# Expert products of a mixture-of-experts layer: plain float32 in four 32-column strips of TensorE instead of split products on the whole array

## The chip, the cores and the metric

The kernel runs on one core of one Trainium2 chip. The time is the device time of one execution in microseconds, the median of several runs. A core has five engines with an instruction stream each: PE (TensorE, matrix products), ACT (ScalarE), DVE (VectorE), POOL (GpSimd) and SP (SyncE, which here only issues DMA transfers). Engines wait for one another and for transfers by semaphores. Matrix products read SBUF and add up in PSUM, which has eight banks of 128 rows by 512 float32.

## The reference

One inference step of a decoder with two layers over 256 prompt rows and 8 sample rows (264 in all), D = 1024, all in float32. The first layer mixes a convolution with stick-breaking attention and has a dense feed-forward part; the second has a retention and then a mixture of experts, which is what the change touches:

```python
logits = (h @ router_w).astype(jnp.float32)
top_val, top_idx = lax.top_k(logits, TOP_K)        # TOP_K = 2 of N_EXPERTS = 8
gates = jax.nn.softmax(top_val, axis=-1)
...
for e in range(N_EXPERTS):
    y = y + combine[..., e:e + 1] * swiglu(h, w_gate[e], w_up[e], w_down[e])
```

with swiglu(h) = (silu(h @ w_gate) * (h @ w_up)) @ w_down and 3584 hidden columns per expert (D_FF_EXPERT). Every row is used by its two chosen experts alone, so 528 rows in all go through the experts.

## The kernel before

The first 700 us are the two mixers, the dense feed-forward part and the routing. The rest is a loop over items, one item being one expert with up to 128 of its rows; each expert that has more rows than fit gets further items. The rows were scattered into a table in DRAM (XS), one tile of rows per item; an item's result goes back to another (YS), and at the end the rows are gathered from there and added up with their gates. The last item's rows are not sent through DRAM but multiplied from YE with a 0/1 matrix (GT, L1266).

An item works through 42 chunks of 1 MiB: for each of seven blocks f of 512 hidden columns two chunks of w_gate (512 rows by 512 columns each), two of w_up, and two of w_down (256 rows by 1024 columns). ORDER sets the sequence: gate, gate, up, up of f, then the two of down of f - 1, which so runs one block behind. SP loads chunks in this order into a ring of seven places (RING places called ring, the rest called MORE) in load_expert (L513).

TensorE does not multiply the weights as they are. ACT copies a chunk to WH with rounding to fp32r (high_moe, L1592), DVE subtracts WH from the chunk and keeps the rest in WL (low_moe, L1688), three places each; the rows are split in the same way, XEH and XEL, and the hidden columns, ATH and ATL. mm3 (L674 to L678) is three fp32r products, high x high, high x low and low x high, that add up in the same bank:

```python
mm(out, lh, rh, start=start, stop=False)
mm(out, lh, rl, start=False, stop=False)
return mm(out, ll, rh, start=False, stop=stop)
```

In the loop PE does this for each f: hidden("gate", f) adds up eight k (128 rows of the weights each) in bank 2, hidden("up", f) in bank 3, every one of 128 rows by 512 columns. ACT takes Silu of bank 2 to SI (L1641), DVE multiplies with bank 3 to AC (L2153), PE turns AC with four transposes into bank 6 (turn_hidden, L1225), ACT and DVE copy that to ATH and ATL, and project_down adds the products with w_down in banks 4 and 5. With f = 4 PE turns the next item's rows (turn_in, L1194; XG to banks 0 and 1). At the item's end ACT copies banks 4 and 5 to YE (L1653), which SP stores with the next item (rows_out, when chunk Y_BACK is loaded); the next rows are loaded to XG with chunk X_NEXT. The first item's rows are loaded with chunk X_FIRST.

The order of the work on each engine is that of the code. SP's queue holds the weight loads and the two row transfers one behind another; each waits for its place. A load into a place waits until DVE has split the chunk seven before (s_lo); ACT's copy waits until PE is through with the chunk three before (through).

Of the kernel before, what the change touches and what calls it, by code (L numbers as in the profile page):

```python
# [34 lines left out]
H = 8  # L35
# [18 lines left out]
MRING = 7  # L54
# [3 lines left out]
FW = 512  # L58
MSTEPS = FE // FW
# [6 lines left out]
MAXI = 12  # L66
TI_N = MAXI + 1
assert MCH % MRING == 0 and MCH % WRING == 0
# [30 lines left out]
def build(nc, x_prompt, x_sample, cache_k, cache_v, cache_conv, state_ret, page_table, const, decay, param, gain_moe,  # L99
# [3 lines left out]
    with ExitStack() as ctx:  # L103
# [6 lines left out]
        ring = sb("ring", [P, RING, CW])  # L110
        WH = sb("WH", [P, WRING, CW], F32R)
        WL = sb("WL", [P, WRING, CW], F32R)
# [127 lines left out]
        MORE = region("moe", "MORE", MRING - RING, CW)  # L240
        used["moe"] = 2 * H * T + 2 * RV
        assert (MRING - RING) * CW <= used["moe"]
        HX = region("moe", "HX", NT, D)
        XG = region("moe", "XG", D)
        XEH = region("moe", "XEH", DK, P, dt=F32R)
        XEL = region("moe", "XEL", DK, P, dt=F32R)
        SI = region("moe", "SI", 2, FW)
        AC = region("moe", "AC", 2, FW)
        ATH = region("moe", "ATH", 2, FW, dt=F32R)
        ATL = region("moe", "ATL", 2, FW, dt=F32R)  # L250
        YE = region("moe", "YE", D)
        LG = region("moe", "LG", NT, E)
# [17 lines left out]
        YO = region("moe", "YO", NT, D, at=2 * H * T + 2 * RV)  # L270
# [4 lines left out]
        OM = AC[:, :, :].rearrange("p a n -> p (a n)")[:, 0:NT * P].rearrange("p (t n) -> p t n", n=P)  # L275
# [5 lines left out]
        XS = nc.dram_tensor("moe_rows_in", [TI_N * P, D], F32).ap()  # L281
        YS = nc.dram_tensor("moe_rows_out", [(MAXI + 1) * P, D], F32).ap()
# [6 lines left out]
        s_ring = [sem(f"s_ring{i}") for i in range(MRING)]  # L289
# [33 lines left out]
        s_lf = sem("s_lf"); s_lfe = sem("s_lfe"); s_lg = sem("s_lg"); s_ht2 = sem("s_ht2")  # L323
        s_hx = sem("s_hx"); s_dest = sem("s_dest"); s_rows = sem("s_rows")
        s_items = sem("s_items")
        s_xl = sem("s_xl"); s_xtp = sem("s_xtp"); s_xeh = sem("s_xeh"); s_xel = sem("s_xel"); s_mm = sem("s_mm")
        s_si = sem("s_si"); s_ac = sem("s_ac"); s_at = sem("s_at"); s_ate = sem("s_ate"); s_atl = sem("s_atl")
# [8 lines left out]
        def slot_of(q):  # L336

            return q % RING if q < C_MOE else (q - C_MOE + C_MOE % RING) % MRING

        def chunk(q):  # L340
            n = slot_of(q)
            return ring[:, n, :] if n < RING else MORE[:, n - RING, :]
# [43 lines left out]
        PLACE = {key: c for c, key in enumerate(ORDER)}  # L386
        X_FIRST = MRING + 1
        X_NEXT = 24
        Y_BACK = 12

        def down_bank(d, half):

# [1891 lines left out]
```

## Time and profile before

| | us |
|---|---|
| median of 3 runs (1692.64 to 1693.39) | 1693.28 |
| span of the profiled execution | 1691.2 |
| PE busy / weight loads / DVE / ACT / POOL | 1628.1 / 1384.8 / 1306.7 / 1059.3 / 81.3 |
| bytes moved | 492.17 MB, mean 291 GB/s |

The chain of waits goes back from the last instruction to what released each step. The rows by line say how long one instruction lasts, but products overlap in the pipeline: the step from one start to the next, in the timeline, is shorter than the duration of one. A plain float32 product is recorded as two passes, each with its own weight load.

### The profile page before, as it was taken

To read this page: it belongs to the slowest core of one execution; us is meant where nothing else is said; L and a number is where in the kernel's file an instruction comes from. 1 tells how busy PE (TensorE), PEld (TensorE's weight loads), DVE (VectorE), ACT (ScalarE), POOL (GpSimd) and SP (SyncE) were. 2 spreads that over 40 slices of the span, in tenths; PEclk is the share of its full clock that TensorE was granted. 3 is DMA by queue.
4 is the path that set the end of the run, shared out by engine and by line. 5 is a ranking of instruction groups with operands and counts; after the bars stand their busy time and mean duration, and the time that the engine had idled before them with its cause. 6 is when DMAs were issued, how large, how long until landed. Compare 5 with 4: busy or idle time off the path is not lost.

```text
span 1691.2 us, 24056 instructions
## 1 busy us (share of the span) xinstructions
PE 1628.1 (96%) x9139; PEld 1384.8 (82%) x9139; DVE 1306.7 (77%) x1150; ACT 1059.3 (63%) x937; POOL 81.3 (5%) x95
## 2 busy tenths in 40 slices
PE   7999999999998989499999999999999999999998
PEld 6966999999997889388788788788788788788885
DVE  5877566656865783688888888888888888888888
ACT  5444544434454763476876877877877877767774
POOL 2024000000011000100000000000000000000300
PEclk9989999999999999799999999999999999999999
DMA  8534399555586327499999999999999999999993
GB/s 296 185 100 128 100 328 309 193 193 190 179 286 235 107 88 270 154 373 364 350 397 362 352 393 366 357 394 359 366 389 354 374 371 355 383 376 358 382 410 119
DMA packets 237524, 492.17 MB, mean 291 GB/s; under 512 B 8765, under 2 KB 66369, under 8 KB 237200
## 3 DMA queue, kind: packets, MB, share of 16 engines
q1 hardware_dynamic: 227960, 457.09, 74.9%
q0 software_dynamic: 9504, 34.24, 5.8%
q8 instruction: 42, 0.69, 0.2%
q14 instruction: 18, 0.15, 0.0%
HBM read 463.82 MB, written 27.95 MB: 291 GB/s over the span
## 4 chain that ended last, share of the span: by engine, by line
PE 86%; ACT 5%; DVE 4%; issue 2%; DMA 1%; POOL 1%; POOLq 0%; ACTq 0%; SPq 0%; DVEq 0%
PE bank L676 26%; PE bank L677 26%; PE bank L678 26%; PE bank L823 2%; PE bank L1225 1%; ACT WH L1281 1%; DVE WL L1688 1%; ACT WH L1592 1%; PE bank L745 1%; ACT L1592 1%; PE bank L1194 1%; DVE WL L1673 1%; PE bank L865 1%; ACT moe_YE L1653 0%; PE bank L1023 0%
## 5 line engine op out<-in xcount | busy, mean ns | idle before, releaser
L1688 DVE TENSOR_TENSOR WL<-moe_MORE,WH 128x2048 fp32r<-128x2048 f32 x192 | 439.2, 2291 | 86.0 <-ACT WH L1592 84.2
L1592 ACT ACTIVATE WH<-moe_MORE 128x2048 fp32r<-128x2048 f32 x192 | 367.7, 1919 | 152.9 <-PE bank L678 152.9
L1688 DVE TENSOR_TENSOR WL<-ring,WH 128x2048 fp32r<-128x2048 f32 x144 | 329.1, 2290 | 59.1 <-ACT WH L1592 59.1
L676 PE MATMUL bank<-WH,moe_XEH 128*128 128x512 f32 x896 | 359.7, 401 | 3.0 <-DVE moe_XEL L2115 2.2
L678 PE MATMUL bank<-WH,moe_XEL 128*128 128x512 f32 x896 | 354.4, 396 | 0.0
L677 PE MATMUL bank<-WL,moe_XEH 128*128 128x512 f32 x896 | 354.2, 395 | 0.0
L1592 ACT ACTIVATE WH<-ring 128x2048 fp32r<-128x2048 f32 x144 | 275.9, 1919 | 89.3 <-PE bank L678 89.3
L676 PE MATMUL bank<-HH,WH 128*128 128x264 f32 x960 | 279.2, 291 | 2.1 <-DVE XT L1705 1.1
L677 PE MATMUL bank<-HL,WH 128*128 128x264 f32 x960 | 274.7, 286 | 0.0
L678 PE MATMUL bank<-HH,WL 128*128 128x264 f32 x960 | 274.3, 286 | 0.0
L1673 DVE TENSOR_TENSOR WL<-ring,WH 128x2048 fp32r<-128x2048 f32 (+1 forms) x79 | 180.8, 2290 | 120.6 <-ACT WH L1281 120.6
L1281 ACT ACTIVATE WH<-ring 128x2048 fp32r<-128x2048 f32 (+1 forms) x79 | 149.0, 1889 | 98.5 <-PE bank L678 98.3
L676 PEld LDWEIGHTS bank<-WH,moe_XEH 128*128 128x128 f32 x896 | 168.9, 188 | 46.1 <-DVE WL L1688 5.7
L678 PEld LDWEIGHTS bank<-WH,moe_XEL 128*128 128x128 f32 x896 | 168.8, 188 | 40.1
L677 PEld LDWEIGHTS bank<-WL,moe_XEH 128*128 128x128 f32 x896 | 169.1, 189 | 37.4
L676 PEld LDWEIGHTS bank<-HH,WH 128*128 128x128 f32 x960 | 183.3, 191 | 7.0 <-issue 5.2
L677 PEld LDWEIGHTS bank<-HL,WH 128*128 128x128 f32 x960 | 183.7, 191 | 0.3
L678 PEld LDWEIGHTS bank<-HH,WL 128*128 128x128 f32 x960 | 182.8, 190 | 0.0
L676 PE MATMUL bank<-WH,moe_ATH 128*128 128x512 f32 x448 | 178.1, 398 | 0.0
L678 PE MATMUL bank<-WH,moe_ATL 128*128 128x512 f32 x448 | 177.0, 395 | 0.0
L677 PE MATMUL bank<-WL,moe_ATH 128*128 128x512 f32 x448 | 176.9, 395 | 0.0
L678 PEld LDWEIGHTS bank<-WH,moe_ATL 128*128 128x128 f32 x448 | 84.2, 188 | 20.1
(352 smaller groups left out, 1791.6 us busy)
## 6 DMA issues: line engine op xcount, KB each, us to landing
moe_MORE<-in_moe_w_gate SPq DMA_DIRECT2D x72, 1024.0 KB, 6.5
moe_MORE<-in_moe_w_up SPq DMA_DIRECT2D x72, 1024.0 KB, 7.2
ring<-in_moe_w_down SPq DMA_DIRECT2D x64, 1024.0 KB, 7.1
moe_MORE<-in_moe_w_down SPq DMA_DIRECT2D x48, 1024.0 KB, 6.7
ring<-in_moe_w_gate SPq DMA_DIRECT2D x40, 1024.0 KB, 6.8
ring<-in_moe_w_up SPq DMA_DIRECT2D x40, 1024.0 KB, 7.0
ring<-in_w_in_odd SPq DMA_DIRECT2D x24, 1024.0 KB, 5.3
ring<-in_ffn_w_gate SPq DMA_DIRECT2D x11, 1024.0 KB, 8.0
```

What stands on the lines that cost most here:

```text
L676: mm(out, lh, rh, start=start, stop=False)
L677: mm(out, lh, rl, start=False, stop=False)
L678: return mm(out, ll, rh, start=False, stop=stop)
L745: last = turn(PB[4 + k % 4][:, t * P:t * P + TOK[t]], x[0:TOK[t], t, k * P:(k + 1) * P], ident[0:TOK[t], 0:TOK[t]])
L823: last = mm(PB[4][:, c % 2 * SEQ:(c % 2 + 1) * SEQ], diag(g)[:, i, :], U[:, c, w:w + SEQ], start=(w == 0), stop=(w == W - 1))
L865: mm(PB[5 + b % 3][:, 0:SBW], C[0:NS, b:b + 1].to_broadcast([NS, P]), QS[:], start=True, stop=True)\
L1194: last = turn(PB[k // 4][:, (k % 4) * P:(k % 4 + 1) * P], XG[:, k * P:(k + 1) * P], ident)
L1225: last = turn(PB[6][:, j * P:(j + 1) * P], AC[:, f % 2, j * P:(j + 1) * P], ident)
L1281: func(WH[:, n % WRING, 0:size(n)], chunk(n)[:, 0:size(n)], ACT.Copy).then_inc(s_hi, 1)
L1592: func(WH[:, q % WRING, :], chunk(q), ACT.Copy).then_inc(s_hi, 1)
L1673: V.tensor_tensor(WL[:, n % WRING, 0:size(n)], chunk(n)[:, 0:size(n)], full(WH[:, n % WRING, 0:size(n)]), ALU.subtract).then_inc(s_lo, 1)
L1688: V.tensor_tensor(WL[:, q % WRING, :], chunk(q), full(WH[:, q % WRING, :]), ALU.subtract)\
```

## The change

The expert products become plain float32 products with the loaded chunk itself as the streamed operand; the split of the weights, of the rows and of the hidden columns goes away in the expert loop (the dense layers keep theirs). An item has 96 rows (SLOT) instead of 128, three strips of 32. The array is used in four strips of 32 columns, each writing its own 32 rows of a bank:

- hidden: strips 0 to 2 hold the item's rows with the first 384 of the 512 hidden columns of a block (a), and strip 3 the last 128 columns of the three row strips beside one another (b). So AC and its transposes have 384 columns, three transposes instead of four.
- project_down: own puts the rows' first 512 output columns into bank 4, strips 0 to 2, and row strip 0's second 512 into strip 3; shared puts row strips 1 and 2's second 512 into bank 5, each in two strips, which hold one half of the sum each.
- At the item's end ACT makes four copies (L1672 to L1675 of the new code), and DVE adds the halves to YE.

The ring has 14 places: five of MORE, and the 9 places of ring, WH and WL as one array MW. Semaphore s_pair counts two chunks, and PE waits for both. A load waits for PE itself (s_mm and s_dn, through), no longer for DVE. In the first item the 14 loads wait for the last uses of the dense layers (expert_free). The fills of XS and YS with zeros are 21 transfers of 96 rows instead of 19 of 128, and MAXI is 13.

```diff
-MRING = 7
+MRING = 14
...
+SLOT = 96
+STRIPS = SLOT // 32
+FM = 3 * P
...
+        def expert_chunk(c):
+
+            n = c % MRING
+            if n < 4:
+                return MORE[:, n, :]
+            if n < 4 + RING:
+                return MW[:, (C_MOE - RING + n - 4) % RING, :]
+            if n < MRING - 1:
+                i = n - 4 - RING
+                return MW[:, RING + WRING * (i % 2) + (C_MOE - WRING + i // 2) % WRING, :]
+            return MORE[:, 4, :]
+
...
             kind, f, half = ORDER[c]
-            return {"gate": (s_mm, 4 * f + half + 1, MHID), "up": (s_mm, 4 * f + half + 3, MHID),
-                    "down": (s_dn, 2 * f + half + 1, MDN)}[kind]
+            return {"gate": (s_mm, 4 * (4 * f + half + 1), 4 * MHID), "up": (s_mm, 4 * (4 * f + half + 3), 4 * MHID),
+                    "down": (s_dn, 4 * (2 * f + half + 1), 4 * MDN)}[kind]
...
+                        sp.wait_ge(*expert_free(c))
+                    elif c >= MRING:
+                        signal, count, per_item = through(c - MRING)
+                        sp.wait_ge(signal, it * per_item + count)
                     else:
-                        sp.wait_ge(s_lo, it * MCH + (q - MRING + 1))
+                        signal, count, per_item = through(MCH + c - MRING)
+                        sp.wait_ge(signal, it * per_item + (count - per_item))
+                    sp.dma_start(expert_chunk(c).rearrange("p (k n) -> p k n", n=src.shape[2]), src)\
+                        .then_inc(s_pair[c % MRING // 2], 16)
```

```diff
+                def landed(c):
+
+                    if c % 2 == 0:
+                        pe.wait_ge(s_pair[c % MRING // 2], it * (32 * MCH // MRING) + 32 * (c // MRING + 1))
+
...
-                        q = C_MOE + PLACE[(kind, f, half)]
-                        pe.wait_ge(s_lo, it * MCH + (q + 1))
-                        wh, wl = (x.rearrange("p (k n) -> p k n", n=FW) for x in parts(q))
+                        c = PLACE[(kind, f, half)]
+                        landed(c)
+                        w = expert_chunk(c).rearrange("p (k n) -> p k n", n=FW)
                         for kk in range(4):
                             k = 4 * half + kk
-                            last = mm3(PB[2 if kind == "gate" else 3][:, :], XEH[:, k, :], XEL[:, k, :],
-                                       wh[:, kk, :], wl[:, kk, :], k == 0, k == DK - 1)
-                        last.then_inc(s_mm, 1)
+                            for s in range(STRIPS):
+                                x = XE[:, k, strip(s)]
+                                a = mm(out[strip(s), 0:FM], x, w[:, kk, 0:FM], start=(k == 0), stop=(k == DK - 1))
+                                b = mm(out[strip(3), s * P:(s + 1) * P], x, w[:, kk, FM:FW],
+                                       start=(k == 0 and s == 0), stop=(k == DK - 1 and s == STRIPS - 1))
+                                if kk == 3:
+                                    a.then_inc(s_mm, 1)
+                        b.then_inc(s_mm, 1)
...
                 def turn_hidden(f):
                     pe.wait_ge(s_ac, it * MSTEPS + f + 1)
-                    for j in range(4):
+                    for j in range(3):
                         last = turn(PB[6][:, j * P:(j + 1) * P], AC[:, f % 2, j * P:(j + 1) * P], ident)
                     last.then_inc(s_at, 1)
...
+                def hidden_columns(f, n, s):
+
+                    at = n * P + 32 * s if n < 3 else s * P + 96
+                    return AT[:, f % 2, at:at + 32]
...
+                    c = PLACE[("down", f, part)]
+                    landed(c)
                     if part == 0:
-                        pe.wait_ge(s_atl, it * MSTEPS + f + 1)
+                        pe.wait_ge(s_ate, it * MSTEPS + f + 1)
...
+                    w = expert_chunk(c).rearrange("p (k n) -> p k n", n=D)
+
+                    def shared(j):
+
+                        n = 2 * part + j
+                        for s in (1, 2):
+                            mm(PB[5][strip(2 * (s - 1) + j), :], hidden_columns(f, n, s), w[:, j, 512:D],
+                               start=(f == 0 and part == 0), stop=(f == MSTEPS - 1 and part == 1))
+
+                    def own(j):
+
+                        n = 2 * part + j
+                        for s, half, to in ((0, 0, 0), (1, 0, 1), (2, 0, 2), (0, 1, 3)):
+                            last = mm(PB[4][strip(to), :], hidden_columns(f, n, s),
+                                      w[:, j, half * 512:(half + 1) * 512],
+                                      start=(f == 0 and n == 0), stop=(f == MSTEPS - 1 and n == 3))
+                            if j == 1:
+                                last.then_inc(s_dn, 1)
+
+                    own(0)
+                    shared(0)
+                    shared(1)
+                    own(1)
```

```diff
             with act.Fori(0, n_items) as it:
-                def turned(f):
-                    act.wait_ge(s_at, it * MSTEPS + f + 1)
+                for f in range(MSTEPS):
+                    act.wait_ge(s_mm, it * (4 * MHID) + 4 * (4 * f + 2))
                     if f >= 2:
-                        act.wait_ge(s_dn, it * MDN + 2 * (f - 1))
-                    func(ATH[:, f % 2, :], PB[6][:, :], ACT.Copy).then_inc(s_ate, 1)
-
-                for c, (kind, f, half) in enumerate(ORDER):
-                    if (kind, f, half) == ("down", MSTEPS - 2, 0):
-                        turned(MSTEPS - 1)
-                    if c + WRING < MCH:
-                        high_moe(it, c + WRING)
-                    if kind == "gate" and half == 1:
-                        act.wait_ge(s_mm, it * MHID + 4 * f + 2)
-                        if f >= 2:
-                            act.wait_ge(s_ac, it * MSTEPS + f - 1)
-                        func(SI[:, f % 2, :], PB[2][:, :], ACT.Silu).then_inc(s_si, 1)
-                        if f >= 1:
-                            turned(f - 1)
-                    if (kind, f, half) == ("down", MSTEPS - 2, 0):
-                        act.wait_ge(s_mm, it * MHID + MHID)
-                        copy_in(it + 1)
-                with act.If(it < n_items - 1):
-                    for c in range(WRING):
-                        high_moe(it + 1, c)
-                act.wait_ge(s_dn, it * MDN + MDN)
+                        act.wait_ge(s_ac, it * MSTEPS + f - 1)
+                    func(SI[:, f % 2, :], PB[2][:, 0:FM], ACT.Silu).then_inc(s_si, 1)
+                act.wait_ge(s_mm, it * (4 * MHID) + 4 * MHID)
+                copy_in(it + 1)
+                act.wait_ge(s_dn, it * (4 * MDN) + 4 * MDN)
                 act.wait_ge(s_yst, it * 16 + pads + N_FILL)
-                for i in range(2):
-                    func(YE[:, i * 512:(i + 1) * 512], PB[4 + i][:, :], ACT.Copy).then_inc(s_yee, 1)
+                func(YT[0:32, :], PB[5][32:64, :], ACT.Copy)
+                func(YT[64:96, :], PB[5][96:128, :], ACT.Copy)
+                func(YE[0:32, 512:D], PB[4][96:128, :], ACT.Copy)
+                func(YE[0:SLOT, 0:512], PB[4][0:SLOT, :], ACT.Copy).then_inc(s_ysum, 1)
...
                 def turned(f):
-                    dve.wait_ge(s_ate, it * MSTEPS + f + 1)
-                    V.tensor_tensor(ATL[:, f % 2, :], PB[6][:, :], full(ATH[:, f % 2, :]), ALU.subtract)\
-                        .then_inc(s_atl, 1)
+                    dve.wait_ge(s_at, it * MSTEPS + f + 1)
+                    if f >= 2:
+                        dve.wait_ge(s_dn, it * (4 * MDN) + 8 * (f - 1))
+                    V.tensor_copy(AT[:, f % 2, :], PB[6][:, 0:FM]).then_inc(s_ate, 1)
...
+                dve.wait_ge(s_ysum, it + 1)
+                V.tensor_tensor(YE[32:64, 512:D], PB[5][0:32, :], YT[0:32, :], ALU.add)
+                V.tensor_tensor(YE[64:96, 512:D], PB[5][64:96, :], YT[64:96, :], ALU.add).then_inc(s_yee, 1)
```

The built programs show what stands on PE where the transposes of a block cut into its products, in the second block: ahead of them the last products of the gate, behind them the first of up; XEH, XEL and XE are the item's rows, C holds the identity. Before:

```order
L676 MATMUL bank<-WH,moe_XEH 128x512
L677 MATMUL bank<-WL,moe_XEH 128x512
L678 MATMUL bank<-WH,moe_XEL 128x512
L1225 MATMUL bank<-C,moe_AC 128x128 [waits s_ac]
L1225 MATMUL bank<-C,moe_AC 128x128 x3
L1214 REGISTER_ALU
L676 MATMUL bank<-WH,moe_XEH 128x512 [waits s_lo]
```

Now:

```order
L1254 MATMUL bank<-MW,moe_XE 32x384
L1255 MATMUL bank<-MW,moe_XE 32x128
L1264 MATMUL bank<-C,moe_AC 128x128 [waits s_ac]
L1264 MATMUL bank<-C,moe_AC 128x128 x2
L1254 MATMUL bank<-MW,moe_XE 32x384 [waits s_pair3]
L1255 MATMUL bank<-MW,moe_XE 32x128
```

The pair of a 384-column and a 128-column product repeats three times for each k, in place of the three whole-array products; the transposes are as wide as before, one fewer, and stand between products of another shape.

On the same engine, the two parts of down of the first block, at the end of the second block. Before, three products repeat four times in each part:

```order
L1230 REGISTER_ALU
L676 MATMUL bank<-WH,moe_ATH 128x512 [waits s_yee,s_atl,s_lo]
L677 MATMUL bank<-WL,moe_ATH 128x512
L678 MATMUL bank<-WH,moe_ATL 128x512
...
L1230 REGISTER_ALU
L676 MATMUL bank<-WH,moe_ATH 128x512 [waits s_lo]
```

Now:

```order
L1278 REGISTER_ALU [waits s_ate,s_pair4]
L1292 MATMUL bank<-MW,moe_AT 32x512 [waits s_yee]
L1292 MATMUL bank<-MW,moe_AT 32x512 x3
L1285 MATMUL bank<-MW,moe_AT 32x512 x4
L1292 MATMUL bank<-MW,moe_AT 32x512 x8
L1285 MATMUL bank<-MW,moe_AT 32x512 x4
L1292 MATMUL bank<-MW,moe_AT 32x512 x4
```

Twelve products a part as before, now of 32 rows each, and one wait for both chunks ahead of the 24.

On ACT, the end of an item, from the copy of the next item's rows on. Before:

```order
L1621 ACTIVATE moe_XEH<-bank 128x512 [waits s_xtp]
L1621 ACTIVATE moe_XEH<-bank 128x512
...
L1651 ISA [waits s_dn]
L1653 ACTIVATE moe_YE<-bank 128x512 [waits s_yst]
L1653 ACTIVATE moe_YE<-bank 128x512
```

Now:

```order
L1658 ACTIVATE moe_XE<-bank 128x384 [waits s_xtp]
L1658 ACTIVATE moe_XE<-bank 128x384
L1670 ISA
L1671 ISA [waits s_dn]
L1672 ACTIVATE moe_YT<-bank 32x512 [waits s_yst]
L1673 ACTIVATE moe_YT<-bank 32x512
L1674 ACTIVATE moe_YE<-bank 32x512
L1675 ACTIVATE moe_YE<-bank 96x512
```

Four copies stand where two stood, and the copies of the next item's first chunks to WH between them are gone.

## Rows read from the trace of the kernel before

**Rows 1.** The page, part 4: the chain that ended last, by engine, by line.

```profile
PE 86%; ACT 5%; DVE 4%; issue 2%; DMA 1%; POOL 1%; POOLq 0%; ACTq 0%; SPq 0%; DVEq 0%
PE bank L676 26%; PE bank L677 26%; PE bank L678 26%; PE bank L823 2%; PE bank L1225 1%; ACT WH L1281 1%; DVE WL L1688 1%; ACT WH L1592 1%; PE bank L745 1%; ACT L1592 1%; PE bank L1194 1%; DVE WL L1673 1%; PE bank L865 1%; ACT moe_YE L1653 0%; PE bank L1023 0%
```

**Rows 2.** Stretch of the loop (busy PE, PEld, DVE, ACT, POOL; clock, DMA, GB/s); page's groups.

```profile
800.00:1000.00 200.00, 199.79 (x885) 160.55 (x884) 172.89 (x97) 151.90 (x104) 0.00 (x0) 1.00 1.00 370
...
L1688 DVE TENSOR_TENSOR WL<-moe_MORE,WH 128x2048 fp32r<-128x2048 f32 x192 | 439.2, 2291 | 86.0 <-ACT WH L1592 84.2
```

**Rows 3.** Timeline of PE in the loop: start us, us, instructions; two items' turn_in.

```profile
900.15 0.40 PE L677 MATMUL bank<-WL,moe_XEH 128*128 128x512 f32 x1
900.38 0.40 PE L678 MATMUL bank<-WH,moe_XEL 128*128 128x512 f32 x1
900.62 1.03 PE L1194 MATMUL bank<-C,moe_XG 128*128 128x128 f32 x8
...
1631.25 1.03 PE L1194 MATMUL bank<-C,moe_XG 128*128 128x128 f32 x8
```

**Rows 4.** Timeline of PE: plain float32 passes on the whole array, first layer.

```profile
142.00 0.81 PE L895 MATMUL bank<-even_Z,C 128*128 128x384 f32 x2
142.65 0.38 PE L896 MATMUL bank<-even_Z,C 128*128 128x128 f32 x2
142.87 0.81 PE L895 MATMUL bank<-even_Z,C 128*128 128x384 f32 x2
```

**Rows 5.** Timeline of PE: four strips side by side, L940 and sample_rows (L1023).

```profile
165.82 0.62 PE L940 MATMUL bank<-even_QN,even_A 128*32 128x512 f32 x2
165.83 0.62 PE L940 MATMUL bank<-even_L,even_A 128*32 128x512 f32 x2
166.27 0.60 PE L940 MATMUL bank<-even_QN,even_A 128*32 128x512 f32 x2
...
166.70 0.60 PE L940 MATMUL bank<-even_QN,even_A 128*32 128x512 f32 x2
...
481.56 0.28 PE L678 MATMUL bank<-HH,WL 128*128 128x264 f32 x1
481.78 1.07 PE L1023 MATMUL bank<-odd_ST,odd_QT 128*32 128x256 f32 x16
482.78 0.39 PE L676 MATMUL bank<-HH,WH 128*128 128x264 f32 x1
```

**Rows 6.** SP's waits from 900 to 1100 us; two stretches with several loads queued.

```profile
SPq L513 <- DVE WL L1688: 154.7, 68, 3.5
...
1600.00:1620.00 20.00, 20.00 (x90) 16.26 (x89) 17.69 (x11) 14.46 (x10) 0.00 (x0) 1.00 1.04 410
1620.00:1640.00 20.00, 20.00 (x94) 16.35 (x93) 16.41 (x10) 14.27 (x9) 0.00 (x0) 1.00 1.04 410
```

**Rows 7.** The chain through routing to the loop's first product: start us, us, what.

```profile
673.41 1.29 ACT WH L1592
674.71 0.41 issue
...
700.37 0.61 ACT moe_XEH L1621
701.00 0.55 DVE moe_XEL L2115
701.65 0.65 DVE moe_XEL L2115
```

**Rows 8.** The end: timeline of ACT, then the chain; a DVE group of the loop.

```profile
1678.55 1.08 ACT L1653 ACTIVATE moe_YE<-bank 128x512 f32<-128x512 f32 x2 [5.15 <-PE bank L678]
...
1679.20 2.95 PE bank L1266 x6
...
L2153 DVE TENSOR_TENSOR moe_AC<-moe_SI,bank 128x512 f32<-128x512 f32 x56 | 38.1, 680 | 0.0
```

**Rows 9.** The page, part 3: the queue that brought PE's program.

```profile
q8 instruction: 42, 0.69, 0.2%
```

More of the change, by code:

```diff
@@ L65 @@
 ARENA = 22816
-MAXI = 12
+MAXI = 13
 TI_N = MAXI + 1
-assert MCH % MRING == 0 and MCH % WRING == 0
+assert MCH % MRING == 0
 CONST = {}
@@ L1235, in project_down @@
-                    wh, wl = (x.rearrange("p (k n) -> p k n", n=D) for x in parts(q))
-                    for j in range(2):
-                        rows = slice((2 * part + j) * P, (2 * part + j + 1) * P)
-                        for half in range(2):
-                            cols = slice(half * 512, (half + 1) * 512)
-                            last = mm3(PB[4 + half][:, :], ATH[:, f % 2, rows], ATL[:, f % 2, rows],
-                                       wh[:, j, cols], wl[:, j, cols], f == 0 and part == 0 and j == 0,
-                                       f == MSTEPS - 1 and part == 1 and j == 1)
@@ L1243, in project_down @@
-                    last.then_inc(s_dn, 1)
+                        pe.wait_ge(s_yee, it + 2)
+                    w = expert_chunk(c).rearrange("p (k n) -> p k n", n=D)
[12 more added lines that the diff above has]
+                                last.then_inc(s_dn, 1)
@@ L1696, in add_down @@
                     prepare(q + n * (half + 1) + (1 if half else 2))
-                    if d == 2 and half == 1:
-                        low_moe(0, 0)
                     if d == 1 and half == 1:
@@ L2155, in _ @@
-                for c, (kind, f, half) in enumerate(ORDER):
-                    if (kind, f, half) == ("up", MSTEPS - 1, 1):
-                        gated(f)
-                    if (kind, f, half) == ("down", MSTEPS - 2, 0):
-                        turned(MSTEPS - 1)
-                    if c + WRING < MCH:
-                        low_moe(it, c + WRING)
-                    if kind == "up" and half == 1 and f < MSTEPS - 1:
-                        gated(f)
-                    if kind == "gate" and half == 1 and f >= 1:
-                        turned(f - 1)
-                    if (kind, f, half) == ("down", MSTEPS - 2, 0):
-                        low_in(it + 1)
@@ L2168, in _ @@
-                with dve.If(it < n_items - 1):
-                    for c in range(WRING):
-                        low_moe(it + 1, c)
+                    V.tensor_tensor(AC[:, f % 2, :], SI[:, f % 2, :], PB[3][:, 0:FM], ALU.mult).then_inc(s_ac, 1)
+                for f in range(MSTEPS):
+                    if f >= 1:
+                        turned(f - 1)
+                    gated(f)
+                turned(MSTEPS - 1)
+                dve.wait_ge(s_ysum, it + 1)
+                V.tensor_tensor(YE[32:64, 512:D], PB[5][0:32, :], YT[0:32, :], ALU.add)
```

154 lines of the change are left out of this document (61 added, 93 removed).

## The prediction

> **What bounds the kernel now.** I read the chain of work that ended last first: PE holds 86% of the span, and the three lines of mm3 (L676 to L678) hold 26% each [rows 1]. So what TensorE does per expert decides. Next the stretches inside the expert loop: in 200 us PE is busy 199.79 at clock 1.00, while the whole split of the weights, ACT's copy to WH and DVE's subtraction to WL, is done beside it: L1688 takes 2291 ns a chunk, 42 chunks are 96 us an item [rows 2]. Taking the split away therefore frees two engines that nothing waits for, and by itself gains nothing; only PE's own time counts. One item lasts 121.8 us: the loop's turn_in stands at 900.62 and, six items later, at 1631.25, and 730.63 / 6 = 121.77 [rows 3]. Eight items are some 974 of the 1691.2 us. In the same rows one fp32r product of 128x512 starts 0.23 us after the last, and an item has 42 chunks x 12 = 504 of them.
>
> **The change part by part.** The sum is made against the profiled span of 1691.2 us; the median, 1693.3, lies 2.1 above it, and I add that at the end.
>
> *Hidden products.* Per k the three fp32r products (0.70 us) become six plain float32 ones: in strips 0 to 2 a product with 384 columns each, in strip 3 three with 128 columns. A plain float32 product is recorded as two passes. Two passes of 384 columns take 0.65 us (142.00 to 142.65) and two of 128 take 0.22 (142.65 to 142.87), on the whole array [rows 4]. If four strips run side by side, each at that pace, strips 0 to 2 need 0.65 us and strip 3 three times 0.218, 0.655. Side by side is what the trace shows where this kernel already writes four strips: sample_rows puts eight plain float32 products of 256 columns, 16 records, into four strips of one bank, and the next work of the main stream starts 1.00 us after them; L940 with 512 columns starts four passes within 10 ns at 165.82 and the next four at 166.27 [rows 5]. I take 0.655 us a k: 7 blocks f x 2 kinds x 8 k = 112 make 73.4 us an item.
>
> *Down products.* Per part each strip gets three products of 512 columns, six passes. L940's rounds come 0.43 us apart (166.27 to 166.70 for the same line) [rows 5]: 2.58 us a part, 14 parts are 36.1 us, against 12 x 0.232 = 2.79 a part now.
>
> *Transposes.* Three instead of four per f and eight in turn_in: 29 x 0.11 = 3.2 us.
>
> *Changing between strips and the whole array.* New: each group of transposes now stands alone between strip products, eight times an item. sample_rows is the precedent: its four rounds of 0.216 (half of L940's 0.43) are 0.86 of the 1.00 us up to the next matmul, and it starts 0.22 instead of 0.12 after the matmul ahead [rows 5]. With a late second matmul behind it I take 0.3 us a visit, 2.4 an item; the bounds are 0 and 0.5, so 0 to 4.
>
> Sum of an item: 73.4 + 36.1 + 3.2 + 2.4 = 115.1 us against 121.8, a gain of 6.7; eight items, 53.6 us. The gain is small because the total of array time is nearly the same: what strips win, two passes at double length per product take back, and only the rows 96 to 127, which nobody needs, are left out.
>
> *Waits.* PE now waits for a pair of landed chunks (s_pair) where it waited for s_lo; behind that wait PE's whole stream is queued. Cover: up to 14 chunks in the ring, where seven plus the three splits stood. SP's weight loads wait for PE itself (s_mm, s_dn) where they waited for DVE. Today SP waits 154.7 of 200 us for slots [rows 6], so the rate of 370 GB/s in the loop is what PE asks for: loads have slack. The rows for the next item (XG, X_NEXT) and the stored rows (Y_BACK) pass the same SP queue, later by chunk number but with the same lead over their readers (more than a block f, 10 us). The waits for Silu, for the gated product and for AT are each covered by at least one part of down, 2.6 us, against DVE's 0.68 for the widest of these operations [rows 8]; narrower tiles make them shorter. No cost.
>
> *Start.* ACT's WH copy of 1.29 us stands in the routing chain, with 0.41 of issue behind it; the next step waits in part for PE, so I take 0.5 of a possible 0 to 1.7. Before the first product XEL's 0.55 + 0.65 us go, and the second copy to XE, hidden so far, comes out [rows 7]: 1.0. First-item loads: six more chunks wait for the last dense products and land while DMA is idle in routing. Together -1.5 us.
>
> *End.* Now the back products start at 1679.20, 0.65 us after the first copy to YE at 1678.55. Then four copies on ACT (two behind one another take 1.08, so 0.6 + 3 x 0.48 = 2.05, bounds 0.3 to 0.6 a copy) and two adds on DVE of at most 0.68 each stand ahead of all six: 2.05 + 1.3 - 0.65 = +2.7 us [rows 8]; nothing hides it.
>
> Together: 1691.2 - 53.6 - 1.5 + 2.7 = 1638.8, and 2.1 more for the median: **1641 us**.
>
> **The rivals.**
>
> (a) *Loads become the bound.* An item moves 44.0 MB of weights and 0.8 MB of rows. With 14 chunks landed at the start, 344 MB remain; PE's pace asks for them in about 916 us, 376 GB/s. The loop moves 370 now, but as PE's demand; between 1600 and 1640, when several chunks are queued, it moves 410 [rows 6]. If 370 were what DMA can do, the last pair lands at 703 + 930 = 1633, its down products and the end add 5 + 15: 1653, with the median's share 1655. At 360 GB/s it would be 1681. For it: PE asks for more than any long stretch shows; against it the 410. The Trainium skill, "DMA: Bandwidth & Descriptors", section "Where 436 GB/s comes from", puts one core's share of HBM at about 358 GB/s; by that the last pair would land at 1664 and the time be 1686. The trace holds 370 over 200 us and 410 over 40, so the measurement decides against that figure here.
>
> (b) *PE's instructions don't arrive fast enough, and the kernel gets slower.* This is the case on the other side. Per item PE issues 540 products now, each a weight load and a pass. Then it is 840 products of two passes and 29 transposes, 1709 pairs: 3.2 times as many in a shorter time. In the hidden products twelve pairs must come per 0.655 us, one per 54.6 ns. The fastest in the trace is sample_rows, four per 0.216 us, 54 ns, but for 16 pairs only [rows 5]; longer streams of small products show 110 ns, which is their own length [rows 4]. Break-even: the 53.6 us are spent when a k takes 0.655 + 53.6 / 896 = 0.715 us, 59.6 ns a pair. At 62 ns a k takes 0.744 us, 112 x 8 x 0.089 = 80 us more than forecast: 1721. At the other bound, 110 ns, a k takes 1.32 us, 2237. I take the value near 54, as that row has the same shape of work, but it proves a burst, not a stream. A second price of the same kind: PE's program went through the instruction queue as 42 packets, 0.69 MB, once [rows 9]; the loop's body was fetched once and ran eight times. A body 3.2 times as long might be fetched again for each item; a stop of 1 to 2.5 us an item, 8 to 20 us, leaves 1649 to 1661.
>
> The Trainium skill, "TensorE: Matmul & The Clock Gate", section "Wait — 56ns, not 53.3ns?", gives two floors between starts of matmuls: about 25 ns, and about 62 where the sequencer has to decode each. By the first (b) is out, by the second a k would take 0.744 us and the time be 1721 as above. The four starts within 10 ns at 165.82 speak for the first.
>
> (c) *Passes start in program order.* The program has a0 b0 a1 b1 a2 b2 and both passes of one product follow each other. If a pass could only start after all ahead of it had started, strips would wait for one another: per k 3 x (0.325 + 0.109) = 1.30 us, and 12 x 0.43 = 5.2 us a part of down, 146 + 73 + 6 = 225 us an item, 2520 us in all. Against it stand the rounds of four in [rows 5], which are not in program order: the first passes of four products start together, though second passes stand between. The same page, Part 3, "The mechanism", calls matmuls strictly first-in first-out in their starts; the trace disagrees here, so this gets 2%.
>
> (d) *Small losses in every pass.* The fp32r products already take 0.232 where a single pass of 512 at half of L940's 0.43 would be 0.215: 8% lost. If strip passes lose 4 to 8% in a long stream, with four strips reading SBUF while loads write it, an item takes 119.5 to 124: 1676 to 1712.
>
> The change does not alter the number of items: the top-2 choice of the reference for these inputs gives no expert more than 82 rows, so eight items of 96 as of 128.
>
> **How the numbers follow.** Forecast, PE-bound at 1625 to 1652: 0.58. (a) or a refetch, 1652 to 1676: 0.14. (d): 0.12, a third of it slower. (b) with 59.6 ns and more: 0.14. (c): 0.02. The low end: k at 0.642 us, no loss at changes, 113 us an item, 1624; I take 1622. The high end has to reach through (a) and most of (d): 1697, which leaves about 0.2 above or below. A difference of 0.2%, 3.4 us, is about what a measurement of this kernel can tell from none; slower by that is the rest of (d), (b) and (c), 0.20; within it 0.05; faster 0.75.
>
> **What would show it.** Items (the period of turn_in) of 115 us; strip 0's passes of 384 columns 0.325 us apart and strip 3's of 128 columns 0.109, without holes; down rounds at 0.43; PE busy as now at clock 1.00; SP still waiting for slots most of the time; DVE and ACT busy under a fifth of the loop. (a) shows as PE idle ended by DMA at pair waits and SP no longer waiting; (b) as idle that ends at issue, at equal pass lengths, or one hole per item; (c) as passes one at a time; (d) as wider spacing in all strips. A lower granted clock in strips, which no row here shows, would make the prediction wrong altogether.

## The result and the profile after

| | before | after |
|---|---|---|
| median of 4 runs | 1692.96 us | 1680.05 us (1678.63 to 1681.99) |
| ratio | | 0.9926, 95% interval 0.9912 to 0.994 |
| span of the profiled execution | 1691.2 us | 1677.4 us |

Faster by 13 us, inside the range that I gave and in the direction that I gave, but a quarter of the 52 us that I forecast. Three quarters of the gain are missing, so the question is where they went.

First the page of the changed kernel: busy time, the instruction queue (packets, MB, share of 16 engines), and the chain by engine.

```profile
PE 1593.2 (95%) x18491; PEld 1338.0 (80%) x18491; DVE 540.9 (32%) x812; ACT 389.6 (23%) x553; POOL 72.4 (4%) x95
...
q8 instruction: 156, 2.56, 0.6%
...
PE 89%; ACT 3%; DVE 3%; issue 3%; DMA 1%; POOL 1%; POOLq 0%; SPq 0%; ACTq 0%; DVEq 0%
```

PE still holds the chain, as in [rows 1], and DVE and ACT are free as forecast. The line that no part of my sum asked for is q8: 156 packets against 42 [rows 9]. PE's waits in the expert loop of the same kernel (line waited for, us in total, times, longest) and its timeline where the first item ends:

```profile
PE bank L1254 <- issue: 25.4, 7, 3.9
```

```profile
814.03 1.04 PE L1292 MATMUL bank<-moe_MORE,moe_AT 128*32 128x512 f32 x8
819.01 0.84 PE L1254 MATMUL bank<-moe_MORE,moe_XE 128*32 128x384 f32 x1 [3.94 <-issue]
819.02 0.42 PE L1255 MATMUL bank<-moe_MORE,moe_XE 128*32 128x128 f32 x1
819.02 0.86 PE L1254 MATMUL bank<-moe_MORE,moe_XE 128*32 128x384 f32 x2
```

Seven times, once between each two items, PE has nothing to do for 3.6 us on average and no engine or transfer releases it. What PE's sequencer does there is seen at the loop's line, first before (L1203), then after (L1228): minimum, median and maximum in ns of the branch, which jumps from the end of the loop's body back to its start.

```profile
L1203 PEldq COMPARE_BRANCH  x8: 83/215/241, 822.4 to 1675.0; - x8
```

```profile
L1228 PEldq COMPARE_BRANCH  x8: 83/6012/6315, 812.4 to 1655.9; - x8
```

The branch takes 6 us instead of 0.2; the last of the eight, which does not jump, takes 83 ns in both. Some 2.4 us of it lie beside products that were still queued, the other 3.6 are the idle time. And behind the idle time the products run at half speed, seen in the stretches that follow (busy times, then the granted clock, DMA share, GB/s):

```profile
819.00:821.00 2.00, 1.99 (x22) 1.75 (x24) 0.18 (x1) 0.07 (x1) 0.00 (x0) 0.50 1.06 389
821.00:823.00 2.00, 2.00 (x26) 1.73 (x22) 0.00 (x0) 0.00 (x0) 0.00 (x0) 0.50 0.94 343
823.00:825.00 2.00, 2.00 (x27) 1.75 (x22) 0.00 (x0) 0.00 (x0) 0.00 (x0) 0.53 0.22 76
825.00:827.00 2.00, 2.00 (x42) 2.00 (x38) 0.00 (x0) 0.00 (x0) 0.00 (x0) 1.00 0.55 131
```

Clock 0.50, the lower level of 1.2 GHz, stands for nearly 6 us after this stop, so some 2.9 us more are lost there; behind the other six stops it stands for some 3 to 6 us. The item period, turn_in to turn_in, comes out of these two rows as (1614.04 - 770.62) / 7 = 120.5 us, where I had 115.1 and [rows 3] 121.8:

```profile
770.62 0.88 PE L1218 MATMUL bank<-C,moe_XG 96*128 96x96 f32 x8
...
1614.04 0.88 PE L1218 MATMUL bank<-C,moe_XG 96*128 96x96 f32 x8
```

The products themselves do what I forecast. In the timeline of an undisturbed k, and in the chain at the last transposes (start, us, what):

```profile
901.73 0.38 PE L1255 MATMUL bank<-moe_MORE,moe_XE 128*32 128x128 f32 x2
901.87 0.49 PE L1254 MATMUL bank<-moe_MORE,moe_XE 128*32 128x384 f32 x2
901.95 0.27 PE L1255 MATMUL bank<-moe_MORE,moe_XE 128*32 128x128 f32 x1
901.97 0.49 PE L1254 MATMUL bank<-moe_MORE,moe_XE 128*32 128x384 f32 x1
902.06 0.38 PE L1255 MATMUL bank<-moe_MORE,moe_XE 128*32 128x128 f32 x2
...
902.38 0.38 PE L1255 MATMUL bank<-moe_MORE,moe_XE 128*32 128x128 f32 x2
```

```profile
1648.44 0.86 PE bank L1285 x8
1649.30 0.86 PE bank L1292 x8
1650.15 0.48 PE bank L1264 x3
1650.63 1.00 PE bank L1292 x8
```

The same place of the pattern comes at 901.73, 902.06 and 902.38: a pass of 384 columns every 0.33 us in each strip, 0.65 a k. Eight passes of 512 in four strips take 0.86, two rounds of 0.43. A visit to the whole array costs 0.48 - 3 x 0.11 + 1.00 - 0.86 = 0.29 us (I had 0.3).

### The profile page after: what moved, and what is told of

Same layout as the page of the kernel before. It is cut to its first block, busy times and chain, and to the rows that moved or that the text cites. A ratio compares the mean times of both kernels' runs of the same rounds, so it can differ in the third digit from the quotient of the medians.

```text
span 1677.4 us, 40950 instructions
## 1 busy us (share of the span) xinstructions
PE 1593.2 (95%) x18491; PEld 1338.0 (80%) x18491; DVE 540.9 (32%) x812; ACT 389.6 (23%) x553; POOL 72.4 (4%) x95
## 4 chain that ended last, share of the span: by engine, by line
PE 89%; ACT 3%; DVE 3%; issue 3%; DMA 1%; POOL 1%; POOLq 0%; SPq 0%; ACTq 0%; DVEq 0%
PE bank L1254 25%; PE bank L1292 12%; PE bank L1255 11%; PE bank L700 9%; PE bank L701 8%; PE bank L702 8%; PE bank L1285 6%; PE bank L1264 2%; PE bank L847 2%; ACT WH L1338 1%; PE bank L769 1%; DVE WL L1695 1%; PE bank L889 1%; PE bank L1218 0%; PE bank L1047 0%
## 5 line engine op out<-in xcount | busy, mean ns | idle before, releaser
L1254 PE MATMUL bank<-MW,moe_XE 128*32 128x384 f32 x3264 | 374.0, 489 | 0.0
L1255 PE MATMUL bank<-MW,moe_XE 128*32 128x128 f32 x3264 | 369.1, 273 | 0.0
L1255 PEld LDWEIGHTS bank<-MW,moe_XE 128*32 128x32 f32 x3264 | 353.2, 110 | 0.0
L1254 PE MATMUL bank<-moe_MORE,moe_XE 128*32 128x384 f32 x2112 | 254.9, 513 | 26.4 <-issue 25.4
L1255 PE MATMUL bank<-moe_MORE,moe_XE 128*32 128x128 f32 x2112 | 252.7, 283 | 0.0
L1255 PEld LDWEIGHTS bank<-moe_MORE,moe_XE 128*32 128x32 f32 x2112 | 239.3, 115 | 2.9
L1254 PEld LDWEIGHTS bank<-MW,moe_XE 128*32 128x32 f32 x3264 | 216.2, 108 | 17.4 <-issue 17.4
L2151 DVE COPY moe_AT<-bank 128x384 f32<-128x384 f32 x56 | 31.2, 558 | 483.2 <-PE bank L1264 483.2
L1254 PEld LDWEIGHTS bank<-moe_MORE,moe_XE 128*32 128x32 f32 x2112 | 145.5, 112 | 43.5 <-issue 42.7
L1292 PE MATMUL bank<-MW,moe_AT 128*32 128x512 f32 x1280 | 168.8, 594 | 0.0
L2158 DVE TENSOR_TENSOR moe_AC<-moe_SI,bank 128x384 f32<-128x384 f32 x56 | 31.1, 555 | 334.3 <-PE bank L1254 334.3
L1292 PEld LDWEIGHTS bank<-MW,moe_AT 128*32 128x32 f32 x1280 | 60.2, 110 | 55.3 <-issue 54.5
L1285 PE MATMUL bank<-MW,moe_AT 128*32 128x512 f32 x640 | 88.2, 592 | 0.0
## 6 DMA issues: line engine op xcount, KB each, us to landing
MW<-in_moe_w_up SPq DMA_DIRECT2D x72, 1024.0 KB, 10.1
```

The lines of the kernel that those rows point to most:

```text
L1254: a = mm(out[strip(s), 0:FM], x, w[:, kk, 0:FM], start=(k == 0), stop=(k == DK - 1))
L1255: b = mm(out[strip(3), s * P:(s + 1) * P], x, w[:, kk, FM:FW], start=(k == 0 and s == 0), stop=(k == DK - 1 and s == STRIPS - 1))
L1285: mm(PB[5][strip(2 * (s - 1) + j), :], hidden_columns(f, n, s), w[:, j, 512:D], start=(f == 0 and part == 0), stop=(f == MSTEPS - 1 and pa ...
L1292: last = mm(PB[4][strip(to), :], hidden_columns(f, n, s), w[:, j, half * 512:(half + 1) * 512], start=(f == 0 and n == 0), stop=(f == MSTE ...
L2151: V.tensor_copy(AT[:, f % 2, :], PB[6][:, 0:FM]).then_inc(s_ate, 1)
```

## The experiments

Theory 1: PE's program for the loop is too long to stay where PE takes its instructions from, so each jump back waits until it is brought again, and the stop drops the clock. Theory 2: the stop belongs to the start of an item (copies to XE, first pair of chunks). Theory 3: PE's instructions can't be brought fast enough for strips anywhere.

**e1_straight**, no jump back:

```diff
-            with pe.Fori(0, n_items) as it:
+            def one_item(it):
...
+            for item in range(E):
+                one_item(item)
+            with pe.If(E < n_items):
+                with pe.Fori(E, n_items) as it:
+                    one_item(it)
```

> The changed kernel with PE's loop over items written out: eight items one behind another, and a loop behind a condition for further ones (there are none with these inputs). Theory 1, PE's program for the loop has to be brought in again at each jump back: the seven stops (25.4 us idle in all) and the half clock behind each (1.3 to 2.8 us, 12.9 us in all) go, some 38 us: 1642 us, more instruction packets than 156 or as many, no idle time at the start of an item. Theory 2, the stop belongs to the start of an item (its rows' copies to XE, its first pair of chunks, the waits issued there): it stays, 1680 us. Theory 3, instructions can't be brought fast enough for strips in any long stream: idle that ends at issue shows up inside the items as well, 1660 us or more.

1644.21 us (1641.56 to 1645.59), ratio 0.972 (0.9697 to 0.9743). The instruction queue brought 147 packets, nearly as many as in the changed kernel, but without a stop; PE's waits from 700 to 1625 us no longer have an issue row. turn_in now stands at 882.64 and, four items later, at 1341.63:

```profile
882.64 0.88 PE L1218 MATMUL bank<-C,moe_XG 96*128 96x96 f32 x8
...
1341.63 0.88 PE L1218 MATMUL bank<-C,moe_XG 96*128 96x96 f32 x8
```

114.75 us an item; I had summed 115.1. Theories 2 and 3 fall. Only the last item is longer, 1578.41 - 1456.37 = 122.04 us from turn_in to turn_in: it waits for a load (see e7_less). One branch is left, over the loop for further items. It takes 3.8 us from 1620.1 on and leaves no idle time at issue, as PE still has products queued and then waits for YE.

**e2_two**, two items in each turn of the changed kernel's loop:

```diff
...
+            with pe.Fori(0, 4) as turn_of:
+                for u in range(2):
+                    one_item(turn_of * 2 + u)
```

> The changed kernel with two items in each turn of PE's loop, four turns. Theory 1: three jumps back instead of seven, each as long as now (5.4 to 6.3 us for the branch), so four stops of 3.6 us and four stretches of half clock go, 4 x 5.5 = 22 us: 1658 us. Theory 2: seven stops stay, 1680 us. Theory 3: 1680 us too, with stops inside the body.

1655.11 us (1653.6 to 1656.34), ratio 0.9784 (0.9762 to 0.9805). Three branches of 6.1 us, 11.3 us of idle time at issue in three places. The time goes with the number of jumps: none 1644, three 1655, seven 1680. By these times the first three jumps cost 11 us and the other four 25. By turn_in a jump costs 5.6 us in e2_two as well (120.37 us with one, 1121.14 to 1241.51; 114.74 without, 1475.93 to 1590.67); e1_straight is not further ahead because its last item loses 7.3 us to the load.

**e3_before_two** and **e4_before_four**, the same edit on the kernel before, with 4 turns of two items and 2 turns of four.

> The kernel before with two items in each turn of PE's loop: a body of some 2200 instructions on whole-array fp32r products, no strips. Theory 1, if a body of this length is too long to stay: three branches of 5 to 6 us instead of 0.215, of which the queued products (some 17 x 0.23 = 3.9 us) cover most, 2 us idle each, with or without half clock behind it: 1697 to 1705 us. If it still stays: 1693 us and branches of 0.2 us. A theory by which strips make the stop: 1693 us.

> The kernel before with four items in each turn, two turns: a body of some 4400 instructions, longer than that of the changed kernel (some 3500). Theory 1: the one jump back takes 5 to 6 us and the instruction queue brings the body a second time, PE idle some 2 us there; time 1693 to 1697 us. A theory by which strips make the stop: the branch takes 0.2 us and nothing is brought again.

e3 1698.51 us (1697.37 to 1699.91), ratio 1.0041 (1.0028 to 1.0053); e4 1695.86 in one run, with 76 packets of instructions. PE's waits in the loop of e3:

```profile
PE bank L676 <- issue: 5.4, 3, 1.9
```

And the branch of its loop, which jumps back three times and the fourth time does not:

```profile
L1261 PEldq COMPARE_BRANCH  x4: 83/4754/4964, 945.1 to 1681.9; - x4
```

The kernel before gets the stop too, once its body is doubled, with branches of 4.7 to 5.1 us in both. So strips are not the cause, the body's length is. Its queued products are longer and cover more: 1.8 us are left of each stop. Half clock follows some of these stops and not others. In e3 the clock is 1.00 behind the first (idle 1.61 us, to 950.12) and the third (1.92 us, to 1442.04), but 0.50 from 1196 to 1198 behind the second (1.86 us, to 1195.22). In e4 it is 0.50 from 1194 to 1197 behind the only one (2.04 us, to 1192.92, which the profile puts down to DVE's split, though the branch ends 0.3 us ahead of it).

**e8_whole**, the changed kernel's products without strips:

```diff
+                            last = mm(out[0:SLOT, :], XE[:, k, :], w[:, kk, :], start=(k == 0), stop=(k == DK - 1))
+                        last.then_inc(s_mm, 4)
```

> The changed kernel with the same plain float32 products and 96 rows, but without strips: each product over the whole array (96 columns of rows), two passes of 512 columns, 0.43 us each. An item is 112 x 0.86 + 14 x 3.44 + 36 x 0.11 = 148 us, eight of them 1187: some 1900 us. PE's loop body is then shorter than that of the kernel before (some 740 instructions against 1080): by theory 1 the jump back takes 0.2 us, PE's program is brought once and no half clock follows it; by a theory under which the stop belongs to the start of an item, 3.6 us of idle stand there here too.

1895.21 us in one run; 41 packets. Against e1_straight's 1644 the strips are worth some 250 us: so much would plain float32 lose on the whole array. And this body, shorter than before's, jumps in 0.2 us:

```profile
L1228 PEldq COMPARE_BRANCH  x8: 83/215/241, 839.3 to 1869.8; - x8
```

**e9_three**, **e10_four** and **e11_two_k** look for the length from which it happens. They leave out part of the hidden products: three, four and two of the eight k stay. The edit, in e10_four (in e9_three the second half has one kk, in e11_two_k each half has one):

```diff
-                        for kk in range(4):
+                        for kk in range(2):
...
-                                if kk == 3:
+                                if kk == 1:
```

> The changed kernel, its loop as it is, with the hidden products of five of the eight k left out (k = 0, 1 and 4 stay), all else kept: the loop's body has some 1760 instructions, between the 1140 of the kernel before (branch 0.215 us) and the 2200 of two of its items (4.8 us). PE then has slack for everything but the loads, so the time, some 1635 us, says little; the branch's length is what is looked at. If a body stays as long as it is under some 2000 instructions: 0.2 us, and the instruction queue brings PE's program once. If the limit lies lower: 4 to 6 us and program brought again for each item. The Trainium skill, page Runtime: NRT & Kernel Launch, section Instruction fetch mechanics, gives PE room for 2048 instructions and says that a taken branch to what is no longer there waits for a fetch: by that 0.2 us here.

> As e9_three with four of the eight k left out (k = 0, 1, 4 and 5 stay): a body of some 2100 instructions. If what decides is the body's length, with a limit of some 2000: the branch takes 4 to 6 us as in the changed kernel, with idle time behind it, and the instruction queue brings the body for each item. If it is strips, or anything else at the start of an item, e9_three and e10_four behave alike.

> As e9_three with six of the eight k of the hidden products left out (k = 0 and 4 stay): a body of some 1420 instructions, between the 1140 that stay and the 1760 that don't (e9_three: 6.2 us a branch). If the limit lies above: 0.2 us and PE's program is brought once; if below: 6.2 us again. A limit of 2048 is excluded already, unless what is fetched ahead counts; a limit at three quarters of it, 1536, would give 0.2 us. If it is strips that make the stop, whatever the length, 6.2 us.

One run each: 1636.17, 1638.8 and 1623.72 us. The branch in e9_three, then in e11_two_k:

```profile
L1228 PEldq COMPARE_BRANCH  x8: 82/6191/6247, 786.6 to 1613.1; - x8
```

```profile
L1228 PEldq COMPARE_BRANCH  x8: 76/208/244, 786.0 to 1599.4; - x8
```

e10_four is as e9_three (6.2 us). The lengths are counted from the trace, two instructions for each pair of weight load and pass (869 pairs a turn in e9_three, 701 in e11_two_k) and some 20 more: a body of some 1760 doesn't stay, one of some 1420 does, and e11 needs 43 packets where e9 needs 108.

The Trainium skill, "Runtime: NRT & Kernel Launch", section "Instruction fetch mechanics", gives PE room for 2048 instructions, filled in order in blocks of 256, and a fetch stall for a taken branch whose target isn't in the current window of two blocks. The traces agree that such a jump stops PE, here for 4.7 to 6.3 us. They differ on the length: bodies of 740 to 1420 instructions, longer than two blocks, jump in 0.2 us, and one of 1760, less than 2048, stops. By the 2048 alone, as I took them ahead of e9_three, its branch would have taken 0.2 us; that was a miss.

A part of the missing room may be taken by what is brought beyond the body. e7_less below has 2688 such pairs fewer than e1_straight and 21 packets fewer, which is 256 instructions a packet; e9_three's body is then 6.9 packets, but its 65 packets more than e11_two_k's are some 9 for each of seven jumps. That this takes up the room, no run shows.

**e7_less**, what the loads allow: e1_straight without the hidden products of two of the eight k, all weights loaded:

```diff
-                        for kk in range(4):
+                        for kk in range(3):
...
```

> e1_straight with the hidden products of two of the eight k left out (k = 3 and 7), all weights still loaded: PE's time of an item falls by 28 x 0.65 = 18 us to some 96 us, so that the loads are the bound; it shows what DMA can do in this pattern. With 410 GB/s: about 1575 us; with 385: about 1612; with 370: about 1650, no gain over e1_straight.

1638.46 us in one run: 18 us of PE's work an item are gone and the time falls by 6. PE's three longest waits from 900 to 1500 us, and the bytes over that stretch:

```profile
PE bank L1255 <- DMA MW<-in_moe_w_up: 28.5, 19, 3.2
PE bank L1293 <- DMA MW<-in_moe_w_down: 19.7, 19, 2.1
PE bank L1255 <- DMA MW<-in_moe_w_gate: 14.9, 11, 2.2
```

```profile
DMA packets 97000, 230.90 MB, mean 385 GB/s; under 512 B 3610, under 2 KB 3610, under 8 KB 96945
```

PE waits for DMA now, and DMA holds 385 GB/s. So 385 is what this pattern of loads moves, not the 410 of [rows 6]. An item of 44.8 MB needs 116.4 us at that rate; e1_straight's 114.75 are a little faster than that, and the head start of 14 chunks carries it through seven items: its ring runs empty once, in the last item, where PE waits 4.7 us for a gate chunk; with slower products behind the wait, that makes the 7.3 us. The Trainium skill's 358 GB/s for one core's share of HBM ("DMA: Bandwidth & Descriptors", "Where 436 GB/s comes from") is not the limit here; the 385 are.

**e6_ring6**, 6 places instead of 14 in e1_straight (MRING = 6).

> e1_straight with 6 places in the ring instead of 14 (three pairs). Theory A, the loads have so little room over PE's pace (392 GB/s asked, 385 moved) that they need a deep queue: with two places in use and at most four loads on their way, PE waits at pairs for DMA, 1660 to 1700 us. Theory B, what sets the rate is DMA itself, whatever is queued, and the ring's depth only gives the head start of its places, 8 MiB or some 21 us of loading: 1645 to 1665 us. Theory C, PE's pace is the only bound: 1644 us as e1_straight.

1668.68 us (1665.51 to 1670.43), 24 more than with 14. DMA moves 383, 379 and 383 GB/s in three stretches of 200 us from 900 on, as with 14 places (385 from 900 to 1100 in e5_tail, which has the same ring). So the rate hardly hangs on the depth, though SP waits 156.4 of 200 us for places here; what is lost is about the head start, 8 MiB / 385 = 21.8 us. That is theory B's mechanism, 4 us above the end that I gave it.

**e5_tail**, the end of e1_straight in another order (ACT copies the first half of YE first, PE's first three back products wait for that alone, DVE's gate operations go ahead of the last adds):

```diff
+                func(YE[0:SLOT, 0:512], PB[4][0:SLOT, :], ACT.Copy).then_inc(s_ysum, 1)
                 func(YT[0:32, :], PB[5][32:64, :], ACT.Copy)
                 func(YT[64:96, :], PB[5][96:128, :], ACT.Copy)
-                func(YE[0:32, 512:D], PB[4][96:128, :], ACT.Copy)
-                func(YE[0:SLOT, 0:512], PB[4][0:SLOT, :], ACT.Copy).then_inc(s_ysum, 1)
+                func(YE[0:32, 512:D], PB[4][96:128, :], ACT.Copy).then_inc(s_ysum, 1)
```

> e1_straight with the end put in another order: ACT copies the rows' first 512 columns to YE first, and the three back products of that half wait for this copy alone; DVE does its twelve gate operations on the gathered rows (4.1 us for each half) ahead of the last item's two adds, not behind them. Theory: in the changed kernel those operations are queued behind the last adds, which wait for ACT's four copies, so they moved to behind the last product (in the kernel before, the first half of them was done by then); then the end is 8 us shorter, 1636 us. Rival, the end is set by the back products at half clock: they take 5.6 us in any order, and no more than 2 us are gained, 1642.

1635.27 us (1633.19 to 1638.8), ratio 0.9654 (0.9638 to 0.967), the fastest here that leaves nothing out. The chain of the changed kernel's end, then of this one:

```profile
1657.64 0.98 PE bank L1292 x8
...
1661.90 0.70 DVE moe_YE L2167
1662.64 5.60 PE bank L1323 x6
1668.27 0.68 DVE moe_YO L2187
1668.94 2.00 DVE moe_YO L2174 x3
```

```profile
1626.00 0.98 PE bank L1293 x8
...
1630.27 0.69 DVE moe_YE L2197
...
1630.99 3.68 DVE moe_YO L2203 x6
```

From the last product's end to the end of the span it is 18.8 us after the change and 10.1 here. The edit changes the order on three engines at once, and the clock at the back products too (1.00 from 1628 to 1634, where the changed kernel has 0.50). What counted is seen in e1_straight, whose end has the changed kernel's order: it is 18.5 us long, and its chain runs through DVE from 1626.99 to the end. DVE before, then after the change:

```profile
1675.87 0.74 DVE L2177 SCALAR_TENSOR_TENSOR moe_YO<-moe_YO,moe_GE,moe_XR 128x512 f32<-128x512 f32 x1
...
1677.96 2.06 DVE L2183 SCALAR_TENSOR_TENSOR moe_YO<-SPARE,moe_GE,moe_YO 128x512 f32<-128x512 f32 x3
```

```profile
1662.62 0.75 DVE L2174 SCALAR_TENSOR_TENSOR moe_YO<-moe_YO,moe_GE,moe_XR 128x512 f32<-128x512 f32 x1
...
1664.72 2.06 DVE L2180 SCALAR_TENSOR_TENSOR moe_YO<-SPARE,moe_GE,moe_YO 128x512 f32<-128x512 f32 x3
1666.82 1.29 DVE L2187 TENSOR_TENSOR moe_YO<-bank,moe_YO 128x512 f32<-128x512 f32 x2
```

These operations of the first half were done 1.6 us after the last product before, and 8.2 us after it now.

## Why the prediction was wrong

- **The step that failed** is the jump back to the loop's start, the second price of rival (b). The sum put it at nothing without a reason, and the rival ("A body 3.2 times as long might be fetched again for each item; a stop of 1 to 2.5 us an item") priced only a short stop. I had the mechanism and the packet row, and gave it a share of 0.14 together with (a). It is the case that came, and the price was too low: a branch of 6 us, 3.6 us of it idle on PE, and half clock behind it, which the step did not have at all. Measured: 120.5 - 114.75 = 5.7 us an item, 40 us in seven, more than the whole miss. e1_straight got 36 us of that back, as its last item loses 7.3 us to the loads and its loop happened to begin 2.7 us earlier (turn_in at 767.89 and 770.62). That 1680 still lies in my range is luck: I had stretched the high end for (d), which did not come.
- **The terms of PE's sum** held: 0.65 us a k (0.655), 0.43 a round (0.43), 0.29 a visit (0.3), 114.75 us an item without the stop (115.1). The four strips run side by side for the whole item, not only for 16 passes, so (c), the first half of (b) and (d) are out. Twelve pairs of weight load and pass come every 0.65 us, 54 ns each, all through the items; of the two floors between starts that the Trainium skill gives ("TensorE: Matmul & The Clock Gate", "Wait — 56ns, not 53.3ns?") the 62 ns do not bind here, and its strict order of starts (Part 3) does not hold across strips: a k takes 0.65 us, not the 1.30 that (c) makes of that order. The four starts within 10 ns of [rows 5], which I took as speaking for the 25 ns, lie under both floors.
- **Loads.** That they had slack was right for the changed kernel, where SP waits 154.8 of 200 us for PE, as it waited 154.7 for DVE before [rows 6]. That DMA could hold 410 was wrong: 385. Rival (a) had the right place and nearly the right rate; with the stop gone the loads are the slower side, by 116.4 - 114.75 = 1.7 us an item, and there the ring's head start counts, which rival (a) had as 14 landed chunks and the sum did not have: 8 places of it are worth 24 us (e6_ring6).
- **The end** was mis-sized: +2.7 forecast, +6.0 by the spans (18.8 us from the last product's end, against 1691.2 - 1678.4 = 12.8 before). Up to the first back product it is 4.0 us against 0.8, so +3.2; the four copies take 0.60 us each, not 0.48. The other 2.8 us are DVE's operations on the gathered rows, a term that I did not have: the first half of them ran from 1675.87 to 1680.02 before, beside the last products, and is now queued behind the adds. The back products at half clock (5.60 against 2.95 us [rows 8]) run beside them and cost 0.2 us at most, since DVE comes to the first two adds of their results without a wait and to the third at 1668.27. I named what waits behind PE, not what waits behind DVE.
- **The start** came out better: the first product at 698.38, where 702.53 - 1.5 = 701.0 was forecast. Of the other 2.6 us 1.7 stand at POOL's last sending of rows to XS in the chain, 2.61 us in all three profiles with items of 128 rows and 0.88 in all with 96; why, no run shows. The rest is less than profiles of the same code differ (first turn_in at 693.1 in e1_straight, 696.3 in e2_two).

The sum: 40.2 of stops and 6.0 - 2.7 = 3.3 at the end, less 2.6 at the start and 0.35 x 8 = 2.8 in the items, makes 38.1 of the 38.6 us between 1638.8 and 1677.4.

## What to carry to other kernels

Count the instructions in a loop's body as one counts bytes in a buffer: PE's body had to be somewhere below 1760 here for the jump back to be free, and a change that makes products smaller makes bodies longer. A stop is priced with what the clock does behind it, and with what the queue still covers ahead of it: a branch of 5 to 6 us cost 2 us a jump behind long queued products (e3_before_two, 6.2 us in three) and 5.7 behind short ones. Where an order of work is fixed, ask for every new wait what is queued behind it on its own engine, and take a sustained rate from a run that starves on it, not from the best 40 us.

## What was not expected of the hardware

- A PE branch back takes 0.2 us with a body of some 1420 instructions and less, and 4.7 to 6.3 us with some 1760 and more; straight-line code of eight items, 147 packets, leaves PE nowhere idle for instructions.
- Each of the seven idle stretches of 3.0 to 3.9 us on PE in the changed kernel was followed by some 3 to 6 us at half clock (0.50). Shorter ones went either way: 1.61 and 1.92 us in e3_before_two were followed by clock 1.00, 1.86 us there and 2.04 us in e4_before_four by some 3 us at half clock. What tells them apart stays open.
- Weight loads in 2 and 4 KB pieces held 379 to 387 GB/s over 200 us stretches whether 6 or 14 places were there to be filled.
